# Attention products with exchanged operands, a head loaded ahead, and a scan step issued by direction

**Profile.** One profiled execution on the slowest core, in us unless ns is written; L12 is line 12 of the kernel. 1 busy time (PEld: TensorE's weight loads), 2 busy tenths in 40 slices (PEclk: granted clock), 3 DMA queues, 4 the chain that ended last, 5 costly groups with the idle time before them and its releaser, 6 DMA issues. The chain is left out here.

```text
span 4518.9 us, 81306 instructions
## 1 busy us (share of the span) xinstructions
PE 3995.2 (88%) x34225; PEld 3323.6 (74%) x34225; DVE 1841.8 (41%) x3182; ACT 1442.5 (32%) x3036; POOL 698.1 (15%) x551
## 2 busy tenths in 40 slices
PE   8999799799889996588898789987986978999998
PEld 2789788698679984388888434456985766888786
DVE  3224377333532125654444554565115552111234
ACT  2111155465531114533333330024114552122133
POOL 0000253110100193133333530000000000000000
PEclk9999899899899998799999889998997988999999
DMA  8233442110422376522222411233224131111121
GB/s 334 73 104 107 121 84 43 43 40 7 183 96 94 117 239 218 201 59 53 59 62 53 156 62 36 90 131 113 94 84 150 39 141 61 50 46 49 38 90 70
DMA packets 291285, 439.68 MB, mean 97 GB/s; under 512 B 76980, under 2 KB 210708, under 8 KB 286399
## 3 DMA queue, kind: packets, MB, share of 16 engines
q1 hardware_dynamic: 290664, 429.81, 29.9%
q10 hardware_dynamic: 288, 5.07, 0.3%
HBM read 315.76 MB, written 124.03 MB: 97 GB/s over the span
## 5 line engine op out<-in xcount | busy, mean ns | idle before, releaser
L387 PE MATMUL g_acc<-g_wh,l_x_high 128*128 128x320 f32 (+5 forms) x1824 | 592.3, 325 | 39.6 <-DVE g_wl L53 33.0
L387 PE MATMUL g_acc<-g_wl,l_x_high 128*128 128x320 f32 (+5 forms) x1824 | 590.4, 324 | 0.0
L387 PE MATMUL g_acc<-g_wh,l_x_low 128*128 128x320 f32 (+5 forms) x1824 | 590.3, 324 | 0.0
L387 PEld LDWEIGHTS g_acc<-g_wh,l_x_high 128*128 128x128 f32 x1824 | 346.7, 190 | 47.9 <-DVE g_wl L53 34.1
L387 PEld LDWEIGHTS g_acc<-g_wl,l_x_high 128*128 128x128 f32 x1824 | 347.1, 190 | 2.8
L387 PEld LDWEIGHTS g_acc<-g_wh,l_x_low 128*128 128x128 f32 x1824 | 346.5, 190 | 2.4
L411 ACT COPY g_o<-g_acc 128x320 f32<-128x320 f32 (+6 forms) x120 | 54.5, 454 | 769.4 <-PE g_acc L387 710.6
L435 DVE COPY g_o<-g_acc 128x320 f32<-128x320 f32 (+6 forms) x120 | 62.7, 524 | 572.3 <-PE g_acc L387 527.1
L3020 PE MATMUL ffi_acc<-l4a_x_high,ffi_wh 128*128 128x512 f32 x704 | 275.0, 391 | 12.0 <-DVE ffi_wl L53 12.0
L3020 PE MATMUL ffi_acc<-l4a_x_low,ffi_wh 128*128 128x512 f32 x704 | 274.7, 390 | 0.0
L3020 PE MATMUL ffi_acc<-l4a_x_high,ffi_wl 128*128 128x512 f32 x704 | 274.6, 390 | 0.0
(11 more groups left out here) (497 smaller groups left out, 9094.8 us busy)
## 6 DMA issues: line engine op xcount, KB each, us to landing
scan_F<-s_FE SPq DMA_DIRECT2D x160, 192.0 KB, 3.9
s_FE<-feat_f SPq DMA_DIRECT2D x10, 2304.0 KB, 7.8
ffi_w<-in_w_ffn_in SPq DMA_DIRECT2D x44, 512.0 KB, 3.8
g_cu<-s_U SPq DMA_DIRECT2D x24, 768.0 KB
pj_o<-s_O SPq DMA_DIRECT2D x26, 512.0 KB, 4.5
front_w<-in_attn_ada_w SPq DMA_DIRECT2D x8, 1536.0 KB, 11.7
front_w<-in_rec_ada_w SPq DMA_DIRECT2D x8, 1536.0 KB, 12.3
g_wr<-in_w_ffn_out SPq DMA_DIRECT2D x44, 256.0 KB, 2.6
```

Of the source, the lines that this page charges most:

```text
L387: mm = pe.matmul(acc[r][:, 0:it["n"]], left, right, start=(k == 0 and q == 0), stop=(k == kt - 1 and q == 2))
```

**Timings so far.**

| what | value |
|---|---|
| median of 3 runs | 4515.94 us (4515.53 to 4524.62) |
| profiled execution, own time | 4520.69 us |
| its span | 4518.9 us |
| TensorE busy | 3995.2 us (88%) |
| VectorE busy | 1841.8 us (41%) |
| ScalarE busy | 1442.5 us (32%) |
| GpSimd busy | 698.1 us (15%) |

**Reference program.**

```python
# q, k, v: heads of 64; n = 1024 latent tokens, 256 context tokens; x and ctx come first
def attn_layer(...):
    u = modulate(x, norm_g, shift[:, None], scale[:, None]) @ w_in       # and the same for ctx
    o_a = neighbourhood_attention(...)    # 8 heads: each query sees a window of 8 x 16 keys and the 256 context keys
    o_b = blockwise_gqa(...)              # 8 query heads, 2 key/value heads: each query sees all 1280 keys
    y = jnp.concatenate([o_a.reshape(b, n, BRANCH_W) * jax.nn.silu(ga),
                         o_b.reshape(b, n, BRANCH_W) * jax.nn.silu(gb)], axis=-1) @ w_out
    x = x + gate[:, None] * y
...
    # neighbourhood_attention, per block of queries
    s_win = jnp.einsum('bqhd,bqkhd->bhqk', q_blk, k_win) * scale + rpb[:, rr_blk, rc_blk][None]
    s_ctx = jnp.einsum('bqhd,bkhd->bhqk', q_blk, k_ctx) * scale
    p = softmax_f32(jnp.concatenate([s_win, s_ctx], axis=-1)).astype(v.dtype)
    return (jnp.einsum('bhqk,bqkhd->bqhd', p[..., :n_win], v_win)
            + jnp.einsum('bhqk,bkhd->bqhd', p[..., n_win:], v_ctx))
...
    # wkv_scan, forwards and backwards over the tokens, 8 heads
    def step(s, inp):
        r_t, w_t, k_t, v_t, kk_t, b_t = inp
        sa = jnp.einsum('bhij,bhj->bhi', s, kk_t)
        s = s * w_t[:, :, None, :] - sa[..., None] * b_t[:, :, None, :] + v_t[..., None] * k_t[:, :, None, :]
        y = jnp.einsum('bhij,bhj->bhi', s, r_t) if emit else None
        return s, y
...
    # _forgetting_attention (second block): causal, 8 heads, c = cumulative log forget gates
    logits = logits + c[:, :, q0:q1, None] - c[:, :, None, :q1]
    logits = jnp.where(mask[None, None], logits, -jnp.inf)
    p = jax.nn.softmax(logits, axis=-1).astype(v.dtype)
    outs.append(jnp.einsum('bhqk,bhkd->bhqd', p, v_blk))
```

**Patch.** In all three attentions the products with the values exchange their operands: the 64 columns of the values are stationary, the 128 columns of turned probabilities move, and even and odd key tiles go to the two halves of the array's columns. ScalarE (`na`, `fox`) or VectorE (`gqa`) copies the result out of PSUM, and one more product against a stack of two identities adds the halves and turns them back. Bias, maximum and negation become one VectorE instruction. In `gqa` VectorE copies the third group of turned probabilities. `na` and `gqa` share the buffers of their heads: the first head of `gqa` is loaded and split while `na` still runs, and `na` doesn't wait for its last store. The first head of `na` is split by ScalarE and VectorE. In the scan the first step is issued for one direction, then for the other, GpSimd makes its operand ahead of the other direction's matrices, and four of the output products of the chunk before go between the two.

```diff
 
 
-def attention_stage(nc, name, ident, K, nk, units, heads, kv_of, q_in, k_in, v_in, o_out, LA, shared, split, table_in=None, window=None, causal=None):
+class HeadBuffers:
+
+
+    def __init__(self, st, nq, nk, nu, split):
+        self.q_raw = [st.sb(f"q_raw{i}", [P, nq]) for i in range(2)]
+        self.k_raw = [st.sb(f"k_raw{i}", [P, nk]) for i in range(2)]
+        self.v = [st.sb(f"v{i}", [P, nk // P, HD]) for i in range(2)]
+        if split:
+            self.q_two = [st.sb(f"q_two{i}", [P, nq], F32R) for i in range(2)]
+            self.k_high = [st.sb(f"k_high{i}", [P, nk], F32R) for i in range(2)]
+            self.k_low = [st.sb(f"k_low{i}", [P, nk], F32R) for i in range(2)]
+        self.o = [st.sb(f"o{i}", [P, nu, 2, HD]) for i in range(2)]
+        self.stored = [st.sem(f"stored{i}") for i in range(2)]
+        self.stores = 0
+
+
+class NextHead:
+
+
+    def __init__(self, st, q_in, k_in, v_in):
+        self.q_in, self.k_in, self.v_in = q_in, k_in, v_in
+        self.q_loaded, self.k_loaded, self.v_loaded, self.k_split, self.q_split = (
+            st.sem(n) for n in ("next_q_loaded", "next_k_loaded", "next_v_loaded", "next_k_split", "next_q_split"))
+
+
+def attention_stage(nc, name, ident, K, nk, units, heads, kv_of, q_in, k_in, v_in, o_out, LA, shared, split, table_in=None, window=None, causal=None, act_moves=False,
+                    keep=None, ahead=None, begun=False):
 
     SMAX = max(sum(n for _, n in u["keys"]) for u in units)
...
-            return window is not None and units[work[w][1]]["bias"] is not None
+            return causal is not None or (window is not None and units[work[w][1]]["bias"] is not None)
+
+        def on_vector(i):
+            return shared and i == 2
+
+        def copied(eng, n):
+            sides = [on_vector(i) for g in groups for i in range(len(g))][:n]
+            eng.wait_ge(turned, len(sides) - sum(sides))
+            if sum(sides):
+                eng.wait_ge(turned_v, sum(sides))
 
         def kv(h):
             return kvs.index(kv_of[h])
+
+        def halves(w):
+            return P if len(units[work[w][1]]["tiles"]) > 1 else HD
...
+                    if h >= 2:
+                        if split:
+                            sp.wait_ge(q_high_out, h - 1)
+                            sp.wait_ge(q_low_out, h - 1)
+                        else:
+                            sp.wait_ge(scored, (h - 1) * NU)
+                    for r in range(2 if split else 1):
+                        sp.dma_start(q_raw[h % 2][r * HD:r * HD + K, :], q_in(h)).then_inc(loaded[h % 2], 16)
...
+                        if h == 0:
+                            sp.dma_start(mask[:, :, :], window.rearrange("c p k -> p c k")).then_inc(const_in, 16)
+                    if lead[g] == h:
+                        if g >= 2:
+                            sp.wait_ge(summed, lead[g - 1] * NU)
+                        sp.dma_start(v[g % 2][:, :, :], v_in(kv_of[h])).then_inc(v_loaded[g % 2], 16)
+
+                def load_next():
+                    sp.wait_ge(k_high_out, heads - 1)
+                    sp.wait_ge(k_low_out, heads - 1)
+                    for r in range(2):
+                        sp.dma_start(k_raw[0][r * HD:r * HD + K, :], ahead.k_in).then_inc(ahead.k_loaded, 16)
+                    sp.wait_ge(q_high_out, heads - 1)
+                    sp.wait_ge(q_low_out, heads - 1)
+                    for r in range(2):
+                        sp.dma_start(q_raw[0][r * HD:r * HD + K, :], ahead.q_in).then_inc(ahead.q_loaded, 16)
+                    sp.wait_ge(summed, (heads - 1) * NU)
+                    sp.dma_start(v[0][:, :, :], ahead.v_in).then_inc(ahead.v_loaded, 16)
+
+                if begun:
+                    sp.wait_ge(ahead.v_loaded, 16)
+                    sp.sem_inc(v_loaded[0], 16)
+                    sp.wait_ge(ahead.k_loaded, QN)
+                    sp.sem_inc(k_loaded[0], QN)
+                    sp.wait_ge(ahead.q_loaded, QN)
+                    sp.sem_inc(loaded[0], QN)
+                else:
+                    load(0)
+                if causal is not None:
...
                         load(h + 2)
+                    elif h + 2 == heads and ahead is not None and not begun:
+                        load_next()
                     if h % 2:
                         sp.wait_ge(normed, (h + 1) * NU)
                         sp.dma_start(o_out(h // 2), o[h // 2 % 2][:, :, :, :]).then_inc(stored[h // 2 % 2], 16)
-                for i in range(2):
-                    sp.wait_ge(stored[i], 16 * (heads // 4))
+                if ahead is None or begun:
+                    for i in range(2):
+                        sp.wait_ge(stored[i], 16 * (base + heads // 4))
...
+                def biases(h):
+                    if window is not None:
+                        if h:
+                            pool.wait_ge(q_low_out, h + 1)
+                        else:
+                            pool.wait_ge(const_in, 16)
+                            pool.wait_ge(plain, 2)
+                        pool.wait_ge(table_loaded[h % 2], 32 * (h // 2 + 1))
+                        if h >= 2:
+                            pool.wait_ge(maxed, (h - 1) * NU)
+                        for c, off in enumerate((8, 6, 4, 2, 0)):
+                            pool.tensor_tensor(bias[h % 2][:, c, CTX:SMAX], table[h % 2][:, off * HD:off * HD + 640], mask[:, c, :], ALU.add).then_inc(bias_ready, 1)
...
+                    if h == 0:
+                        biases(h)
+                        continue
...
+                if ahead is not None and not begun:
+                    pool.wait_ge(scored, (heads - 1) * NU)
+                    pool.wait_ge(ahead.k_loaded, QN)
+                    high(pool, k_high[0][:, :], k_raw[0][:, :]).then_inc(ahead.k_split, 1)
+                    pool.wait_ge(ahead.k_split, 1)
+                    low(pool, k_low[0][:, :], k_raw[0][:, :], k_high[0][:, :]).then_inc(ahead.k_split, 1)
+                    pool.wait_ge(ahead.q_loaded, QN)
+                    high(pool, q_two[0][:, :], q_raw[0][:, :]).then_inc(ahead.q_split, 1)
+                    pool.wait_ge(ahead.q_split, 1)
+                    low(pool, q_two[0][HD:P, :], q_raw[0][HD:P, :], q_two[0][HD:P, :]).then_inc(ahead.q_split, 1)
...
@@ -828,11 +918,18 @@
                     if w >= NPO:
                         pe.wait_ge(normed, w - NPO + 1)
                     for i, tl in enumerate(groups[w]):
-                        pe.wait_ge(turned, first[w] + i + 1)
+                        copied(pe, first[w] + i + 1)
                         for t in tl:
-                            mm = pe.matmul(po[w % NPO][:, 0:HD], probT[w % 2][:, t, :], v[g % 2][:, u["tiles"][t], :],
-                                           start=(t == 0), stop=(t == len(u["tiles"]) - 1))
+                            half = slice(t % 2 * HD, (t % 2 + 1) * HD)
+                            mm = pe.matmul(po[w % NPO][half, 0:P], v[g % 2][:, u["tiles"][t], :], probT[w % 2][:, t, :],
+                                           start=(t < 2), stop=(t >= len(u["tiles"]) - 2))
                     mm.then_inc(summed, 1)
+
+                def flip(w):
+                    if w == 0:
+                        pe.wait_ge(two_out, 2)
+                    pe.wait_ge(moved, w + 1)
+                    pe.matmul(po[w % NPO][:, P:P + HD], oT[w % 2][0:halves(w), :], two[0:halves(w), :], start=True, stop=True).then_inc(flipped, 1)
 
                 if shared:
                     score(0)
@@ -843,9 +940,11 @@
                         if w < N and parts(w)[1]:
                             score(w, 1)
                         turning(w - 1, (0, 1))
+                        if w >= 2:
+                            flip(w - 2)
+                        turning(w - 1, (2,))
                         if w + 1 < N:
                             score(w + 1)
-                        turning(w - 1, (2,))
                         mix(w - 1)
                 else:
                     for w in range(N + LA):
@@ -853,8 +952,11 @@
                             turning(w - LA, (0, 1))
                         if w < N:
                             score(w)
+                        if w > LA:
+                            flip(w - LA - 1)
                         if w >= LA:
                             mix(w - LA)
+                flip(N - 1)
...
+                def move(w):
+                    act.wait_ge(summed, w + 1)
+                    if w >= 2:
+                        act.wait_ge(flipped, w - 1)
+                    nc.scalar.copy(oT[w % 2][0:halves(w), :], po[w % NPO][0:halves(w), 0:P]).then_inc(moved, 1)
+
+                if split and not begun:
+                    act.wait_ge(k_loaded[0], QN)
+                    nc.scalar.copy(k_high[0][:, :], k_raw[0][:, :]).then_inc(k_high_out, 1)
+                    act.wait_ge(loaded[0], QN)
+                    nc.scalar.copy(q_two[0][:, :], q_raw[0][:, :]).then_inc(q_high_out, 1)
```

(173 more changed lines are left out.)

34 lines of the change are left out of this document (16 added, 18 removed).

**Estimate beforehand.** TensorE was taken to bound the kernel where the change acts. Gains of 42 (grouped), 22 (neighbourhood), 23 (between them), 8 (other first heads) and 30 (scan) sum to 125 us, so 4390 us; range 4315 to 4450.

**After the run.** Faster: a run takes 2.9% less time than it did.

The kernel after takes 4386.46 us (median of 4 runs, 4382.7 to 4388.03) against 4515.73 us before: a ratio of 0.9709 (of the means), with a 95% interval of 0.9692 to 0.9726. The forecast was 4390 us. The profiled execution took 4382.7 us, with a span of 4380.9 us.

What follows compares the result with a forecast made beforehand.

Steps and rivals of the forecast that it cites:

- The price of the exchanged products: Attentions, products with values: half-width tiles work side by side at 0.055 us a record, 1.1 us instead of 2.34 per full grouped unit.
- The way to the slower side: Half-width products run one after another at the old price, 224 turning products and moves add 80 us: about 4535 us; slower 0.05.
- The grouped attention: Main stretch of the grouped attention: products with values get shorter on 64 full units, 42 us gained.
- 0.65 us gained per full unit: Grouped attention: products at 1.1 us instead of 2.34, less turning back (about 0.25) and change of form (about 0.3).
- The product that turns the result back: Grouped attention, each full unit: an added cost of about 0.25 us.
- The change of form: Grouped attention, each full unit: leaving and entering the half-width form costs about 0.3 us.
- The neighbourhood attention: Neighbourhood attention: about 0.35 us gained on 64 units, 22 us; fused bias, maximum and move relieve VectorE, not the limit.
- Between the two attentions: Stretch between neighbourhood and grouped attention, 33 us with TensorE busy 8.24, shrinks to about 10: 23 us gained.
- The other first heads: First heads other than at the stretch between the two attentions: about 8 us gained.
- The forgetting attention itself: Forgetting attention: with fewer tiles a unit, it comes out even.
- The scan: Scan: of TensorE's 43.6 us wait in 20 chunks for the first step's second operand, about 30 us comes back.
- an earlier first direction: Scan, first step: together with four output products in TensorE's gap, it should bring back about 30 us.

**Why the total was right and half of its terms were not.**

**The main cause.** The forecast was 4390 us, the time 4386.46. The kernel went from 4515.73 to 4386.46 us by two parts of about equal weight. With the old scan put back alone it took 4445.82 us: the scan brought 59.4 us. The other 70 us are the attentions, and there the cause is that products on the two column halves of TensorE's array work side by side: with all key tiles sent to one half, the kernel took 4546.57 us, 160 us more than with both, and more than before the change.

**The price of the exchanged products: right.** The prediction took 0.055 us a record. A full unit of the grouped attention has 20 records in 1.31 us, which is 0.053 us each by the pitch of the weight loads (1.07 us for 20); the rest is the last record running out. With one half only they took 2.40 us. The Trainium skill's page "TensorEngine Tiling (Array Packing)", section "Tiling Modes", says that different tiles of the array can load and multiply in parallel; 1.31 against 2.40 us agrees.

**The way to the slower side: its condition was the right one.** The prediction had about 4535 us if the half-width products ran one after another. The run that forces just that took 4546.57 us.

**The grouped attention, 42 us forecast, 18.1 measured: wrong.** The step that failed is the 0.65 us gained per full unit. The unit fell by only 0.30 us, from 4.51 us (911.37 to 915.88 in the trace before) to 4.22 us (904.77 to 908.99 after), because of two terms of that sum:

- The product that turns the result back was put at 0.25 us, without a wait. It holds 0.46 us of the unit (905.64 to 906.10): the change issues the next scores behind the third group of turned probabilities, so that group stands for 0.26 us with nothing to do but wait for ScalarE's copy of the first. With the old order put back, a full unit takes 3.93 us, 0.58 less than before the change and near the forecast 0.65, and the kernel took 4371.41 us, 15.1 us less than with the change as it was made.
- The old products were put at 2.34 us, which runs to the end of their last record, and the new ones at 1.1 us, their pitch alone. From the start of the products to the start of the scores behind them it was 2.16 us (913.40 to 915.56) and is 1.24 us (907.40 to 908.64): 0.92 us gained.

The change of form, put at 0.3 us, was about right. The weight loads pause for 0.36 us ahead of the half-width products and for 0.17 us behind them, but TensorE still works at the scores all through the first pause (the last runs from 907.08 to 907.47). From start to start the scores ahead of the products take 1.11 us instead of 1.03, and the products 1.24 us at a pitch of 1.07 for 20: some 0.25 us in all, an estimate from these figures. The Trainium skill's page "TensorEngine Tiling (Array Packing)", section "Tiling Modes", says that a change of tiling mode drains TensorE; the two pauses agree.

**The neighbourhood attention, 22 us forecast, 30.4 measured: the right sign, partly for another reason.** A full unit in the steady stretch fell by only about 0.17 us (643.95 to 647.05 before, 641.88 to 644.81 after), 11 us on 64 units. Most of the rest is idle time that TensorE lost, 20.2 us before (240.5 - 220.32) and 5.5 after. The prediction said that VectorE isn't the limit; between heads the chain through it was. What TensorE waited for there, before and after:

```profile
PE na_pt L820 <- ACT na_prob L868: 14.9, 7, 2.1
```

```profile
PE na_pt L910 <- ACT na_prob L971: 3.7, 15, 0.5
```

ScalarE's exponential in turn had waited 12.0 us for VectorE's division of two units before. After the change it waits for that of four units before, and one VectorE instruction of 1.09 us stands in for three (0.82, 0.41 and 1.09 us). Which of the two shortened the wait was not run apart.

**The starts.** Between the two attentions 23 us were forecast and 19.3 came (32.9 to 13.6). The other first heads were to give 8 and gave 1.8. In the neighbourhood attention the split by ScalarE and VectorE does bring the first scores 5.0 us forward (540.41 to 535.37), but the unit then waits for GpSimd's bias, which waits for the mask and starts only 1.15 us earlier than before. Before and after:

```profile
542.74 7.54 POOL L779 TENSOR_TENSOR na_bias<-na_table,na_mask 128x640 f32<-128x640 f32 x5 [2.38 <-issue]
```

```profile
541.59 7.55 POOL L823 TENSOR_TENSOR na_bias<-na_table,na_mask 128x640 f32<-128x640 f32 x5 [541.14 <-DMA na_mask<-in_window_mask]
```

In the forgetting attention TensorE's wait ahead of the first scores fell from 18.2 to 16.4 us, yet the stretch from the scan's end to these scores is as long as before (924.5 and 924.4 us); what took the 1.8 us back, no run tells. The forgetting attention itself came out even, as forecast.

**The scan, 30 us forecast, 59.4 measured by putting the old scan back: wrong in size.** The step that failed is "should bring back about 30": it sized the gain by one wait of TensorE, 43.6 us for the second operand of the first step. That wait did fall by 29.8 us, to 13.8. What came on top, in the traces, where the scan fell by 64.8 us:

- Other idle time, 12 us: TensorE's whole idle time in the scan fell by 41.9 us.
- The clock. In the scan before, the granted clock is at 0.50 (1.2 of 2.4 GHz) in twelve stretches of 3.4 us, each beginning within 2.6 us of the end of that wait; after the change there is none behind the scan's start. Here is one in the windows view of the kernel before (PEclk is the third number from the end), with the wait ahead of it and the stretch behind it:

```profile
2210.00:2213.50 3.50, 1.71 (x47) 1.58 (x49) 2.51 (x6) 0.87 (x3) 3.42 (x6) 1.00 0.00 0
2213.60:2217.00 3.40, 3.40 (x70) 3.40 (x68) 1.36 (x4) 0.66 (x3) 2.92 (x3) 0.50 0.02 5
2217.00:2220.40 3.40, 3.40 (x109) 3.33 (x105) 1.54 (x4) 0.87 (x4) 0.00 (x0) 1.00 0.02 5
```

  Busy all the while, TensorE gets through 70 records at half clock and 109 at full. The part of a chunk from the first product with that operand to VectorE's last instruction of the inverse takes 16.2 us without such a stretch and mostly 17.5 us with one (496 records each). With the old scan and useless products in its wait the kernel took 4436.26 us instead of 4445.82: 9.6 us came back without any useful work moved, for eight stretches fewer. At 1.2 us each, net of what the useless products cost, twelve stretches are worth about 14 us.
- Of the 22.9 us by which TensorE's busy time fell at an equal number of records, about 9 are then left over, and no run tells what they are.

**Which part of the scan's change did it.** With the four output products back in their old places the kernel took 4413.64 us, so moving them into the wait is worth 27.2 us. The other 32.2 us (4445.82 - 4413.64) go, by subtraction, to the new order on GpSimd and VectorE, which makes the first step's operand earlier, and to the return of the full clock that came with it; these two were not run apart. Issuing the first step by direction, the part that the prediction named first ("an earlier first direction"), brings nothing: with both directions issued in a row behind the filled wait the kernel took 4384.26 us.

So that the total came within 4 us of the forecast is luck: the scan's 35 us too many (64.8 against 30 in the traces) and the grouped attention's 24 too few stand against each other.

**What to carry to other kernels.**

Where a product has 64 columns on the moving side, exchange the operands and give each column half its own tile; here the gain hung on both halves being fed in turn, and the turn-back, the change of form and any wait that the new order opens come off it. When a wait of an otherwise dense TensorE goes away, count the clock that it cost as well as the wait. Price a reordering by what it uncovers: scores that used to cover a copy were worth 15 us here.

**What the runs showed of the hardware.**

- Half-width float32 products: 20 records of 128x64 stationary and 128 moving columns took 1.31 us on two column halves in turn and 2.40 us on one. One half alone is no faster than the full-width form with 64 moving columns (2.34 us).
- In the scan before, TensorE waited 43.6 us over 20 times, and in 12 of 20 chunks the granted clock stood at 1.2 GHz for 3.4 us from about the end of that wait. With the old scan put back alone it did so in nine chunks, and with useless products in the wait in one. With the output products back in their old places and the earlier operand, the wait was 34.6 us over 21 times, and no such stretch followed one.
- A half-clock stretch of 3.4 us cost about 1.2 us of time, by the useless products; within the trace before, chunks with and without one differ by about 1.3 us. The Trainium skill's page "TensorE: Matmul & The Clock Gate", section "Terms", puts the penalty at the throttled time times the missing share of the clock, which is 1.7 us for 3.4 us at half; the measured 1.2 and 1.3 us decide. In the stretch shown, TensorE got through 70 of the 109 records of the next one, more than half.
